# A conditioned attention and state-space layer on eight cores: W_ada summed along rows of its transpose, kv and four blocks summed while h is made, C and head queries with moving weights

**Trace summary.** The page is one execution under the profiler, slowest core; times in us unless marked ns, Lnnn a source line. Parts: engine busy times, 40 slices in busy tenths (PEclk is TensorE's granted clock), DMA queues, the critical chain, the costliest instruction groups (busy, mean ns, idle before and its releaser), DMA issues.

```text
span 547.1 us, 6105 instructions; the slowest of 8 cores (540.5 to 547.1 us)
## 1 busy us (share of the span) xinstructions
PE 462.9 (85%) x2261; PEld 306.2 (56%) x2261; DVE 237.3 (43%) x500; ACT 135.3 (25%) x218; POOL 117.6 (21%) x83
## 2 busy tenths in 40 slices
PE   1942799895999997999999999999999639976674
PEld 1942796765655875587778777867643233211111
DVE  3599749539136752236663585624620130000002
ACT  2302345223343532233232233312110000100000
POOL 0079025217110431114333143311000010000000
PEclk9999998665999998999996999989999968999997
DMA  8999805646260716169255662666289999999991
GB/s 218 317 328 330 286 6 170 210 124 223 75 211 22 252 57 231 38 245 292 74 205 225 231 215 93 230 211 228 95 251 301 332 362 282 335 340 315 326 367 40
DMA packets 33149, 118.90 MB, mean 217 GB/s; under 512 B 3808, under 2 KB 4064, under 8 KB 33120
## 3 DMA queue, kind: packets, MB, share of 16 engines
q1 hardware_dynamic: 33120, 118.52, 65.1%
HBM read 118.24 MB, written 0.26 MB: 217 GB/s over the span
## 4 chain that ended last, share of the span: by engine, by line
PE 58%; issue 20%; DMA 10%; DVE 6%; ACT 2%; SPq 2%; POOL 0%; POOLq 0%; DVEq 0%; ACTq 0%
PE bank L709 26%; DMA raw<-in_w 10%; PE bank L769 9%; PE bank L695 3%; PE bank L729 2%; PE bank L682 2%; PE bank L722 2%; DVE ada L1101 2%; PE bank L877 2%; PE bank L862 1%; SPq L617 1%; PE bank L827 1%; DVE ev L1101 1%; PE bank L742 1%; PE bank L740 1%
## 5 line engine op out<-in xcount | busy, mean ns | idle before, releaser
L709 PE MATMUL bank<-h_parts,whi 128*128 128x512 f32 (+1 forms) x512 | 149.8, 381 | 0.0
L519 POOL TENSOR_TENSOR wlo<-raw,whi 128x1024 fp32r<-128x1024 f32 (+1 forms) x36 | 85.2, 2372 | 185.5 <-ACT whi L514 185.5
L709 PEld LDWEIGHTS bank<-h_parts,whi 128*128 128x128 f32 x512 | 94.6, 199 | 27.6 <-issue 12.1
L709 PE MATMUL bank<-h_parts,wlo 128*128 128x512 f32 (+1 forms) x256 | 95.8, 374 | 0.0
L1194 DVE SCALAR_TENSOR_TENSOR cv<-bank,vec,cv 128x255 f32<-128x255 f32 (+3 forms) x192 | 66.5, 413 | 48.9 <-ACT cv L958 48.8
L1101 DVE SCALAR_TENSOR_TENSOR ada<-raw,silu_c,ada 128x512 f32<-128x512 f32 x68 | 70.3, 1046 | 18.8 <-DMA raw<-in_w 17.3
L769 PE MATMUL bank<-raw,xt 128*64 128x512 f32 x160 | 41.8, 614 | 18.0 <-DMA raw<-in_w 15.4
L709 PEld LDWEIGHTS bank<-h_parts,wlo 128*128 128x128 f32 x256 | 50.9, 199 | 8.5
L514 ACT ACTIVATE whi<-raw 128x1024 fp32r<-128x1024 f32 (+1 forms) x36 | 36.6, 1022 | 45.8 <-DMA raw<-in_w 45.7
L1356 DVE COPY tmp<-bank 128x512 f32<-128x512 f32 x2 | 1.4, 692 | 98.9 <-PE bank L778 98.9
L1396 POOL TENSOR_TENSOR rstd<-ms,minus_half 64x1 f32<-64x1 f32 (+2 forms) x7 | 6.4, 920 | 172.6 <-DVE ms L1132 172.6
(11 more groups left out here) (197 smaller groups left out, 509.8 us busy)
## 6 DMA issues: line engine op xcount, KB each, us to landing
raw<-in_w SPq DMA_DIRECT2D x217, 512.0 KB, 9.8
xt<-in_xt SPq DMA_DIRECT2D x4, 512.0 KB, 9.8
raw<-in_w SPq DMA_DIRECT2D x4, 352.0 KB, 19.1
con<-in_con SPq DMA_DIRECT2D x1, 604.5 KB, 6.7
out<-tmp SPq DMA_DIRECT2D x1, 256.0 KB, 2.0
row<-in_row SPq DMA_DIRECT2D x1, 160.0 KB, 3.6
vec<-in_vec SPq DMA_DIRECT2D x1, 141.0 KB, 2.2
pos<-in_pos SPq DMA_DIRECT2D x1, 2.5 KB, 2.1
```

What stands on the lines that cost most here:

```text
L519: eng.tensor_tensor(wlo[:, s % RING, 0:n], raw[:, SPLITS[s] % RAW, 0:n], whi[:, s % RING, 0:n].bitcast(F32), ALU.subtract).then_inc(done, 1)
L709: ins = pe.matmul(out, wx[:, s % RING, cols], hx[:, k, toks], start=k == 0 and m == 0, stop=k == KC - 1 and m == 2)
```

**Starting point.**

- median of 3 runs: 547.8 us (547.51 to 559.66)
- the profiled execution: slowest core 4, span 547.1 us; the eight cores 540.5 to 547.1 us
- mean granted TensorE clock, the two dies: 0.930 and 0.932
- busy: TensorE, its weight loads, VectorE, ScalarE, GpSimd: 462.9, 306.2, 237.3, 135.3, 117.6 us
- HBM read: 118.24 MB, 217 GB/s over the span
- chain that ended last: PE 58%, issue 20%, DMA 10%, DVE 6%

**Task.**

```python
mod = silu(c) @ w_ada + b_ada            # c (1, 1024), w_ada (1024, 6144): shift1, scale1, gate1, shift2, scale2, gate2
h = rms_norm(x, g_pre_mix) * (1.0 + scale1) + shift1
q_lat, kv_lat, k_rope, z, xbc, dt_raw, gate_a, gate_b = split_cols(h @ w_in, IN_SIZES)
attn = mla_attention(q_lat, kv_lat, k_rope, positions, g_q_lat, g_kv_lat, w_uq, w_ukv) @ w_o_attn
ssm = mamba2_mixer(z, xbc, dt_raw, ...) @ w_o_ssm    # xbc = silu(conv4(xbc)) -> X (2048), B (1024), C (1024)
merged = sigmoid(gate_a) * attn + sigmoid(gate_b) * ssm
x = x + gate1 * rms_norm(merged @ w_out, g_post_mix)
h2 = rms_norm(x, g_pre_mlp) * (1.0 + scale2) + shift2
x = x + gate2 * rms_norm(square(relu(h2 @ w_ff1)) @ w_ff2, g_post_mlp)
```

**Change tried.** The shift1 and scale1 columns of W_ada, and all others, come as rows of the transpose: one unit holds 128 features of mod by the 1024 rows, and one VectorE instruction multiplies it by silu(c), which is spread over the partitions at the start, and sums it along the row, with the bias. The groups of ones-matmuls (`ada_t`) are gone. The stream brings shift and scale of chunk c, then the rows of kv and of the first four blocks (B0, B1, X0, X1) that chunk c needs; h is made chunk by chunk, and each chunk is added at once to kv and to these four blocks, which take all eight PSUM banks. VectorE makes the low parts of these weights, ScalarE adds the shift and makes the high part of h, GpSimd zeroes the seams. The eight C blocks (128 weights stationary, 68 tokens moving) become two products with 128 tokens stationary and 512 weight columns moving, then transposes. The head queries are made with ql stationary and the weights moving, then transposed. x is the first thing that is loaded; constants come later, two of them and c on ScalarE's queue.

```diff
 def steps():
-    order = adas[0] + adas[1][:3] + [("rmsx",)] + adas[1][3:]
-    order += [("ada_t", 0), ("rep_x",)] + adas[2] + [("ada_t", 1)]
-    for n in range(3, FIRST_ADA):
-        order += adas[n] + [("ada_t", n - 1)]
-    order += [("ada_t", FIRST_ADA - 1), ("h",), ("kv",), ("mm", "ql", 0, 0, 2), ("ev", "ql", 0), ("fold", "ql", 0),
-              ("kd",)]
+    order = [("crep",), ("rmsx",), ("rep_x",)]
+    for c in range(KC):
+        order += [("mod", c), ("kb", c)]
+    order += [("kv",)]
...
-        blocks += [("B", g), ("B", g + 1), ("C", g), ("C", g + 1)]
-        blocks += [("X", 2 * g + f) for f in range(4)]
+        blocks += [("B", g), ("B", g + 1)] + [("X", 2 * g + f) for f in range(4)]
...
+    adas = [("ada", m) for m in range(2 * KC, MODS)]
+    ahead = {0: [("pre",) + BLOCKS[HEAD]], 1: [("pre",) + BLOCKS[HEAD + 1]]}
+    links = {2: [("mm", "ql", 0, 0, 2), ("ev", "ql", 0), ("kd",)],
+             3: [("fold", "ql", 0), ("dt_own",)], 4: [("qrms",), ("dt_sum",)], 5: [("qrep",), ("lat_t",)],
+             6: [("uq",), ("seg",)], 7: [("uq_t",)], 8: [("uk",), ("qr_t",), ("kr_t",)], 9: [("sc",)]}
+    links |= {11 + kb: [("turn_p", kb)] for kb in range(TB)} | {15: [("pv",)], 16: [("uv",)]}
+    c_steps = {3: ("cc", 0), 9: ("cc", 1)}
+    first_fill = 3
...
+        for _ in range(2 if adas and at >= HEAD else 0):
+            order += [adas.pop(0)] if adas else []
+        order += ahead.get(at, [])
+        if at >= HEAD + 2:
+            order.append(("pre", kind, f))
+        order += links.get(at, [])
...
+LO_BY = ["dve" if _s < HEAD_SPLITS or STREAM[_u][0] == "C" else "pool" for _s, _u in enumerate(SPLITS)]
...
@@ tensor
-            elif kind == "ada_t":
-                n = step[1]
-                out = free_a(pe, step)
-                pe.wait_ge(S["ada_v"], n + 1)
-                sums = ada_sums(n)
-                for cc in range(4):
-                    for m, part in enumerate(sums):
-                        ins = pe.matmul(out[:, cc:cc + 1], part[:, cc * P:(cc + 1) * P], ones[:, 0:1],
-                                        start=m == 0, stop=m == len(sums) - 1)
...
+            elif kind == "kb":
+                c = step[1]
+                outs = [free_a(pe, ("kv",), 0), free_a(pe, ("kv",), 1), W[0], W[1]]
+                kv, sb_ = (SPLIT_AT[name, 0, c // KV_ROWS] for name in ("kv", "sb"))
+                lo_ready(pe, kv)
+                pe.wait_ge(S["h_edge"], c + 1)
+                at_k = slice(c % KV_ROWS * KVD, (c % KV_ROWS + 1) * KVD)
+                for tb in range(TB):
+                    for n, (hx, wx) in enumerate(((hhi, whi), (hhi, wlo), (hlo, whi))):
+                        ins = pe.matmul(outs[tb][:, 0:KVD], hx[:, c, tb * P:(tb + 1) * P], wx[:, kv % RING, at_k],
+                                        start=c == 0 and n == 0, stop=c == KC - 1 and n == 2)
...
+                lo_ready(pe, sb_)
+                for j in range(HEAD):
+                    at_w = (c % KV_ROWS * HEAD + j) * P
+                    for n, (wx, hx) in enumerate(((whi, hhi), (whi, hlo), (wlo, hhi))):
+                        ins = pe.matmul(head_bank[j][:, :], wx[:, sb_ % RING, at_w:at_w + P], hx[:, c, :],
+                                        start=c == 0 and n == 0, stop=c == KC - 1 and n == 2)
+                ins.then_inc(S["kb_done"], 1)
...
+            elif kind == "cc":
+                out = free_a(pe, step)
+                for part in range(C_UNITS):
+                    s = SPLIT_AT["C", step[1], part]
+                    lo_ready(pe, s)
+                    for r in range(C_ROWS):
+                        k = part * C_ROWS + r
+                        for m, (hx, wx) in enumerate(((hhi, whi), (hhi, wlo), (hlo, whi))):
+                            ins = pe.matmul(out[:, :], hx[:, k, WIN - P:WIN], wx[:, s % RING, r * CB:(r + 1) * CB],
+                                            start=k == 0 and m == 0, stop=k == KC - 1 and m == 2)
...
-                for h in range(HEADS):
-                    for r in range(RC):
-                        ins = pe.matmul(out[:, h * OWN:(h + 1) * OWN],
-                                        raw[:, un[r] % RAW, h * P:(h + 1) * P], ql[:, r, :],
-                                        start=r == 0, stop=r == RC - 1)
+                for r in range(RC):
+                    for m in range(2):
+                        ins = pe.matmul(out[m * OWN:(m + 1) * OWN, :], ql[:, r, :],
+                                        raw[:, un[r] % RAW, m * CB:(m + 1) * CB], start=r == 0, stop=r == RC - 1)
...
@@ scalar
+            if kind == "mod":
+                c = step[1]
+                if c % KV_ROWS == 0:
+                    hi_of(act, c)
+                    hi_of(act, c + 1)
+                act.wait_ge(S["h_t"], c + 1)
+                act.wait_ge(S["ada_v"], ADA_ORDER.index(KC + c) + 1)
+                act.activation(hhi[:, c, :], xt[:, c, :], ACT.Identity, bias=mod[:, c:c + 1]).then_inc(S["h_hi"], 1)
+                act.activation(h_own[:, c, :], xt[:, c, PREV:WIN], ACT.Identity, bias=mod[:, c:c + 1])\
+                   .then_inc(S["h_own"], 1)
...
@@ vector
-        def modulate(unit):
...
-            for k in range(part * rows, (part + 1) * rows):
...
-                    ins = dve.scalar_tensor_tensor(to, w, silu_c[:, k:k + 1], to, ALU.mult, ALU.add)
...
+        def modulate(m):
+            u = UNIT_AT["ada", m, 0]
             landed(dve, u)
+            w = raw[:, u % RAW, :]
+            dve.tensor_tensor_reduce(w, w, silu_c[:, :], 1.0, vcol("b_ada", m), ALU.mult, ALU.add,
+                                     mod[:, m:m + 1]).then_inc(S["ada_v"], 1)
...
+            if kind == "mod":
+                c = step[1]
+                if c == 0:
+                    taken(dve, ("crep",), 1)
+                if c % 2 or c == 0:
+                    modulate(c)
+                modulate(KC + c)
+                dve.wait_ge(S["ada_v"], ADA_ORDER.index(KC + c) + 1)
+                step_v(dve.scalar_tensor_tensor(g_mix[:, c:c + 1], mod[:, KC + c:KC + c + 1], 1.0,
+                                                vcol("g_pre_mix", c), ALU.add, ALU.mult))
+                if c == 0:
+                    taken(dve, ("rep_x",))
+                    dve.wait_ge(S["x_kept"], 1)
+                dve.scalar_tensor_tensor(xt[:, c, :], xt[:, c, :], g_mix[:, c:c + 1], x_inv, ALU.mult, ALU.mult)\
+                   .then_inc(S["h_t"], 1)
+                if c % 2 == 0:
+                    lo_of(dve, c)
+                    lo_of(dve, c + 1)
+                elif c + 1 < KC:
+                    modulate(c + 1)
+                dve.wait_ge(S["h_hi"], c + 1)
+                dve.scalar_tensor_tensor(hlo[:, c, :], xt[:, c, :], mod[:, c:c + 1], hhi[:, c, :].bitcast(F32),
+                                         ALU.add, ALU.subtract).then_inc(S["h_lo"], 1)
...
@@ gpsimd
+            if kind == "mod":
...
+                pool.wait_ge(S["h_hi"], c + 1)
+                pool.wait_ge(S["h_lo"], c + 1)
...
+                pool.tensor_tensor(edge, edge.bitcast(F32), seam3, ALU.mult).then_inc(S["h_edge"], 1)
```

More of the change, by code:

```diff
@@ L81 @@
 CON_COLS = 0
-for _name, _n in (("ident", P), ("tri", P), ("strict", P), ("ones", P), ("fold", OWN), ("sel", OWN),
-                  ("freq", HALF), ("mask", WIN), ("valid", TB), ("seam", 3 * (CORES - 1))):
+for _name, _n in (("ident", P), ("tri", P), ("strict", P), ("sel", OWN), ("mask", WIN), ("valid", TB), ("seam", 3 * (CORES - 1))):
     CON[_name] = (CON_COLS, _n)
@@ L161, in fill_in @@
             later[0].append(("fold",) + step[1:3])
[L163 to L169, removed]
+    for at, (kind, f) in enumerate(BLOCKS):
+        for _ in range(2 if adas and at >= HEAD else 0):
[4 more added lines that the diff above has]
+        order += links.get(at, [])
         later.append([])
@@ L172, in steps @@
         order.append(("conv", kind, f))
-        if kind != "C":
-            later[T_LATE].append(("turn", kind, f))
+        later[T_LATE].append(("turn", kind, f))
+        if at in c_steps:
+            order.append(c_steps[at])
+            later[0].append(("cc_t", c_steps[at][1]))
+            later[1].append(("cc_s", c_steps[at][1]))
         if kind == "X" and f % 2 == 1:
@@ L181, in steps @@
                         later[m].append((step, p))
-        if filled * len(blocks) < (at + 1) * spread:
+        while at >= first_fill and filled * (len(BLOCKS) - first_fill) < (at + 1 - first_fill) * spread:
             filled += 1
@@ L214 @@
     _units = []
[L215 to L218, removed]
+    if _s[0] == "mod":
+        _units = [("ada", _s[1], 0, True), ("ada", KC + _s[1], 0, True)]
+    elif _s[0] == "kb" and _s[1] % KV_ROWS == 0:
+        _units = [("kv", 0, _s[1] // KV_ROWS, False), ("sb", 0, _s[1] // KV_ROWS, False)]
+    elif _s[0] == "ada":
+        _units = [_s + (0, True)]
+    elif _s[0] == "cc":
+        _units = [("C", _s[1], _h, False) for _h in range(C_UNITS)]
     elif _s[0] == "uq":
@@ L244, in of_later_ada @@
```

(105 more changed lines are left out.)

304 lines of the change are left out of this document (129 added, 175 removed).

**Forecast.** It took the kernel as bound by W_ada transfers and VectorE's sums up to 61 us, TensorE to about 410 us, then the weight stream. Gains of 38 + 13 + 6 + 4 = 61 us, less 3, gave 489 us, range 474 to 508.

**Outcome.** Run time went down by 5.9%.

The changed kernel takes 515.4 us (median of 4 runs, 514.52 to 516.31) against 547.65 us beside it: a ratio of 0.941, 95% interval 0.938 to 0.944, so 32 us are gained. The forecast was 489 us (474 to 508), 58 us gained. The profiled execution shows 513.2 us on its slowest core, core 5.

The account below looks back on a forecast made before the run.

Parts of the forecast that it names:

- the head: Up to the end of kv and four blocks: eight chunks end at about 64 us instead of 102, 38 us gained.
- about 5 us a chunk: In the head: stream 4.4 us, TensorE 4.9 us and VectorE some 5 us for each chunk.
- The start of the chunks: In the head: chunks can start at 22 us, when the rms factor can be there.
- The work taken from TensorE in the middle: Middle: C products give 11 to 14 us, ones-matmuls gone 6 us, wide head-query matmuls 4 us.
- I take off 3 for new waits when four convolutions queue up at once: Deduction of 3 us for new waits from the summed gain of 61 us.
- VectorE's rate: Rival: VectorE paces at contended rates, 10 us a chunk in the head and over 10 a block behind, about 550 us.
- The tail: Last stretch, paced by the weight stream at 333 GB/s: stays as it is, 136 us long.

**Why the forecast of 489 us was wrong and the direction right.**

The measured time is 515.4 us, 32 us less than before. The main cause of the gain is the head: kv and four blocks are finished at 73.0 us, where kv alone was finished at 78.9 us and four blocks more would have taken 22.7 us. The main cause of the gap to the forecast is new standstill of TensorE in the middle, the stretch between the head and the first output product on `zs`: 37.0 us instead of 12.4. Of it some 14 to 16 us come from the 32 later sums of W_ada in VectorE's queue: with these sums left out and the same bytes transferred the standstill was 21.5 us, against 35.3 and 37.0 us in two runs that had them. The head gave 9 us less than forecast as well, while TensorE's work in the middle fell by some 6 us more.

- **The head, forecast to give 38 us, gave 28.6.** That stream, TensorE and VectorE would all need about 5 us a chunk was right: a pair of chunks took VectorE 10.0 to 10.1 us, and with the head's sums cut to 16 columns the head ended only 3.8 us sooner. Two terms were off. The start of the chunks was put at 22 us and came at 26.4: TensorE's sum of the squares of x over partitions took 13.8 us and ended at 21.1 us, and the rms factor was made and spread over the partitions only 5.3 us later. And the last chunk was counted like the others, while it has nobody to overlap with: 7.8 us from its scaling on VectorE over ScalarE, VectorE, GpSimd and 24 matmuls. Just ahead of it a VectorE instruction on one column took 2.24 us beside a GpSimd low part; in the other chunks it took 0.16 us.
- **The work taken from TensorE in the middle was forecast well.** Four blocks moved away, wide C products instead of eight narrow blocks, no groups of ones-matmuls and wide query matmuls were to free 22.7 + 23 = 46 us; its busy time there fell by 52 us (315.8 to 264.2, medians of the cores), and by some 49 us between cores of the same granted clock, 0.92 (315.5 to 266.5 us on core 0).
- **The step that failed is "I take off 3 for new waits when four convolutions queue up at once".** The standstill grew by 24.6 us, eight times that term, and the long waits lie far behind the four convolutions. The forecast named VectorE's rate as the danger and did not look at where its sums stand in its queue; its rate was no problem there, as it stood idle for 139 us of the 305 us of the middle. Before, the units of W_ada were spread over most of the middle, one at nearly every block; now they come in bunches of two to six, eight in a row once, 2.4 to 14 us long, ahead of instructions of less than half a microsecond that attention and scan need next. On the slowest core TensorE stood 12.0 us before one of these, of which 5.0 us were VectorE's own waits for two landings, and 10.1 us before another.
- **Neither part of a bunch is the cause alone.** With the sums cut to 16 columns the first wait was still 9.3 to 10.0 us, for a unit that had not landed. With their transfers cut instead it was 8.8 to 11.0 us, the last with two of four sums stretched to 3.35 us beside GpSimd; the second wait then fell to some 4 us. With the sums placed in front of convolutions only, the first wait fell to 1.9 us and a wait of 8.6 us stood behind six sums. With each sum taken at its own step the waits were 8.9 and 3.3 to 7.6 us. Each of these gave back 3 to 6 us of the middle; only leaving the sums out of the queue gave back 15 to 16.5, and that takes away their time, their waits for landings and their drag on GpSimd together. What share of it a better order could keep is not shown: the two other orders that were run kept 3 to 4 us.
- **About 9 us of the standstill are left without the sums** (21.5 against 12.4 us). The waits seen there are short ones of 2 to 3.5 us; the three longest, for kv's banks to be emptied (3.5), for dt (3.4) and for the query latent (3.0), are not among the waits of the kernel before. Why they are new was not tested; in the new order fewer other products stand beside these steps.
- **The tail stayed**, 136.5 and 135.5 us, bound by the stream, as forecast. Nothing of the gain was given back there.

**What to carry to other kernels.**

When work that can wait is put more densely on an engine that is far from full, look at where its pieces stand in the queue and who waits for the small instruction behind them, and not at its busy share: VectorE was busy for 55% of the middle and still TensorE stood for 22 us in two places behind it. A look-ahead rule has to be read again when the order that it walks over changes: one that had mostly taken one unit at a time took up to six. And a pipeline by chunks costs its first input and its last chunk in full; count them apart from the rate.

**What the runs showed of the hardware.**

- VectorE and GpSimd stretch each other. A sum of 1024 columns took 1.27 us alone (in a row one came every 1.20 us) and up to 3.4 us beside a low part on GpSimd; the low part took 2.4 us in the median and 3.0 us in the mean of the kernel (2.37 us in the mean of the kernel before). Even a VectorE instruction on one column was stretched, from 0.16 to 2.24 us; core 5 of the kernel after:

```profile
61.25 3.38 POOL L546 TENSOR_TENSOR wlo<-raw,whi 128x1024 fp32r<-128x1024 f32 x1
...
62.42 2.24 DVE L1210 SCALAR_TENSOR_TENSOR g_mix<-mod,vec 128x1 f32<-128x1 f32 x1
```

  It ends at 64.66 us, with GpSimd's at 64.63. The Trainium skill, page "SBUF — State Buffer", section "Who interferes with whom", has VectorE and GpSimd share a pair of ports under an exclusive lock, taken by a VectorE instruction with two inputs in SBUF against one of GpSimd that reads SBUF. By that rule the trace agrees: all these instructions have two inputs there.
- A standstill costs more than its own length. Behind the wait that ended at 230.8 us on core 5, 24 block matmuls took 7.15 us, against 5.67 us in the kernel before: pairs of them took 1.05 us and, from 235.6 us on, 0.63 us, which are the 1.2 and the 2.4 GHz level. On core 3 the granted clock was 0.61 from 220 to 230 us, with TensorE 53% busy there and 46% in the ten before, and 1.00 from 230 to 240 us, with TensorE busy throughout. Core 5:

```profile
233.13 1.05 PE L733 MATMUL bank<-h_parts,whi 128*128 128x512 f32 x2
...
235.60 0.63 PE L733 MATMUL bank<-h_parts,whi 128*128 128x512 f32 x2
```
